# One output-projection product per attention step, folds in the last convolution step, no zero products

### What does this kernel compute?

```python
def conv_branch(b, cg, h, gate_c, w):
    return jax.nn.silu(gate_c) * (b * short_conv(cg * h, w))

def latent_attention(...):      # softmax(q k / sqrt(128)) v over 256 + 4096 keys, 8 heads of 128
    ...
        attn = jax.nn.silu(ga) * latent_attention(q, k, v, kc, vc)
        conv = conv_branch(b, cg, hh, gc, conv_w[layer])
        y = jnp.concatenate([attn, conv], axis=-1) @ w_out[layer]
        x = x + gate[:, None, :] * y
    return rms_norm(x, final_norm_g)
```

### What does the change do?

The last convolution step takes its groups in the order 1, 2, 3, 0 rather than 1, 2, 0, 3, so its SiLU comes earlier and the product with b last; the first scores wait only for the SiLU, and ScalarE asks for Exp once at the end of the convolution. Two folds are done by VectorE in the last convolution step, two at attention steps 3 and 8, and the others one at a time, every six steps, up to step 99; before, they came in runs of four from steps 4, 8, 22 and 39. The early projection starts at step 2 instead of 9 and has single products spread over the steps instead of pairs. The two products with zeros that opened the two output banks at each iteration are left out; the first product with V in each bank opens it.

```diff
+        def groups(i):
+            return (1, 2, 0, 3) if i < 7 else (1, 2, 3, 0)
-        FIRST = 9
-        fold_at = {}
-        for c, i0 in enumerate((4, 8, 22, 39)):
-            for k in range(4):
-                fold_at[i0 + k] = (c, 4 * k)
+        FIRST = 2
+        fold_at = {3: (1, 8), 8: (1, 12), 30: (2, 8), 36: (2, 12), 42: (3, 8), 48: (3, 12)}
+        for k in range(8):
+            fold_at[57 + 6 * k] = (k // 2, k % 2 * 4)
-        fill = [(n, j) for n in range(16) for j in range(4)]
+        fill = [(n, j) for n in range(16) for j in range(8)]
-            while n < len(fill) and n < (i - FIRST) * 64 // (132 - FIRST):
+            while n < len(fill) and n < (i - FIRST) * 128 // (132 - FIRST):
...
-                    for j in range(2):
-                        e.matmul(bank(4 + j, 260), zeros_bf[:], KT[:, 0, 0:260], start=True, stop=False)
...
-                                     V[:, ch, g, :], start=False, stop=ch == NCHUNK - 1 and q % 2 == 1)
+                                     V[:, ch, g, :], start=ch == 0 and q % 2 == 0, stop=ch == NCHUNK - 1 and q % 2 == 1)
...
             e.wait_ge(*act_gc("silu", 7, 1))
+            scores(0)
             e.wait_ge(*vec_cv("b", 7, 1))
-            scores(0)
...
-                    e.wait_ge(*vec_fold(c, 8 + j // 2 * 4))
-                    if n == 0 and j == 0:
-                        e.wait_ge(*vec_gate(7))
-                        e.wait_ge(*pool_mix(7))
-                    if j == 0 and n > 0:
-                        e.wait_ge(*vec_early(n - 1))
-                    for kc in (8 + 2 * j, 9 + 2 * j):
-                        r = y(blk, c, kc, 7, kc == 8, kc == 15)
-                    if j == 3:
+                    if n % 4 == 0 and j % 4 == 0:
+                        e.wait_ge(*vec_fold(c, 8 + j))
+                    if n == 0:
+                        e.wait_ge(*pool_mix(j))
+                    if j == 0:
+                        e.wait_ge(*(vec_early(n - 1) if n else vec_gate(7)))
+                    r = y(blk, c, 8 + j, 7, j == 0, j == 7)
+                    if j == 7:
                         r.then_inc(pe_early.up(n))
...
+            e.activation(out=smx[:, 3:4], in_=eps_sb[:], func=AF.Exp)
...
-            e.wait_ge(*vec_cv("b", 7, 1))
+            e.wait_ge(*vec_cv("a2", 7))
...
+                if i == 7:
+                    fold(0, 8)
+                    fold(0, 12)
```

More of the change, by code:

```diff
@@ L110, in emit @@
         ones_f = fixed("ones_f", [128, 128])
-        zeros_bf = fixed("zeros_bf", [128, 128], BF16)
         sh_bf = fixed("sh_bf", [128, 16, 2], BF16)
@@ L308, in freed @@
                 return vec_cv("uh", i)
-            g, tt = (1, 2, 0, 3)[(k - 1) // 2], (k - 1) % 2
+            g, tt = groups(i)[(k - 1) // 2], (k - 1) % 2
             if g == 1:
@@ L563, in tensor @@
                 use += 1
-                for g in (1, 2, 0, 3):
+                for g in groups(i):
                     for tt in range(2):
@@ L878, in scalar @@
                     e.wait_ge(*pe_cv(i, 3, tt))
-                    e.activation(out=sgc[:, tt * 512:tt * 512 + 512], in_=bank((use + 7 + tt) % 7),
+                    e.activation(out=sgc[:, tt * 512:tt * 512 + 512], in_=bank((use + 1 + 2 * groups(i).index(3) + tt) % 7),
                                  func=AF.Silu).then_inc(act_gc.up("silu", i, tt))
                 use += 9
+            e.activation(out=smx[:, 3:4], in_=eps_sb[:], func=AF.Exp)
             def y_root(blk):
@@ L939, in vector @@
             e.memset(ones_f[:], 1.0)
-            e.memset(zeros_bf[:], 0.0)
             e.memset(eps_sb[:], EPS).then_inc(vec_const.up("eps"))
@@ L1173, in gate, with fold @@
                 tt(gate_rows(j), bank(7, 256), gate_rows(j), ALU.add).then_inc(vec_gate.up(j))
+            def fold(c, k0):
+                e.wait_ge(*d_wo[c]("w"))
+                e.wait_ge(*vec_gate(2 * c + 1))
+                w = wo[c][:, k0:k0 + 4, :]
+                tt(w, w, gate_bc[:, c * 512:c * 512 + 512].unsqueeze(1).broadcast_to([128, 4, 512]),
+                   ALU.mult).then_inc(vec_fold.up(c, k0))
             e.wait_ge(*d_gbc())
@@ L1206, in vector @@
                     e.wait_ge(*pe_cv(i, 0, t))
-                    tt(acc2[:, s0], bank((use + 5 + t) % 7), acc_c[:, s0], ALU.mult).then_inc(vec_cv.up("b", i, t))
+                    tt(acc2[:, s0], bank((use + 1 + 2 * groups(i).index(0) + t) % 7), acc_c[:, s0], ALU.mult).then_inc(vec_cv.up("b", i, t))
                 use += 9
@@ L1230, in mix @@
                    ALU.mult).then_inc(vec_on.up("mix", it))
[L1232 to L1236, removed]
             def y_add(blk, c, b):
```

### What did one profiled run look like?

The page is one execution under the profiler, slowest core; times in us unless marked ns, Lnnn a source line. Parts: engine busy times, 40 slices in busy tenths (PEclk is TensorE's granted clock), DMA queues, the critical chain, the costliest instruction groups (busy, mean ns, idle before and its releaser), DMA issues.

```text
span 1039.2 us, 18121 instructions; the slowest of 8 cores (1026.5 to 1039.2 us)
## 1 busy us (share of the span) xinstructions
PE 933.2 (90%) x7064; PEld 525.6 (51%) x7064; DVE 368.4 (35%) x620; ACT 471.4 (45%) x646; POOL 50.6 (5%) x65
## 2 busy tenths in 40 slices
PE   0368999879678999999999999989999999999996
PEld 0234455445345444444444444656666666666652
DVE  0013024355778694222221223754111022232236
ACT  1002213534655453000000001878998888877753
POOL 2020000100000000110111111000000000000000
PEclk9658999989988999999999999899999999999998
DMA  8999995895655545956775554931110412020224
GB/s 116 162 169 163 172 167 105 144 167 127 121 102 123 122 81 110 168 98 112 122 119 89 106 93 81 171 94 52 62 59 35 158 67 82 1 82 1 83 82 162
DMA packets 25586, 112.58 MB, mean 108 GB/s; under 512 B 1952, under 2 KB 10144, under 8 KB 17952
## 3 DMA queue, kind: packets, MB, share of 16 engines
q0 software_dynamic: 15312, 78.65, 46.0%
q1 hardware_dynamic: 10192, 32.78, 9.2%
HBM read 177.48 MB, written 12.58 MB: 183 GB/s over the span
## 4 chain that ended last, share of the span: by engine, by line
PE 75%; DMA 14%; DVE 4%; ACT 4%; issue 3%; POOL 0%; DVEq 0%; ACTq 0%; another core or an unknown queue 0%; POOLq 0%
PE PS L570 22%; PE PS L349 12%; PE PS L606 10%; PE PS L621 10%; PE PS L590 10%; DMA wm<-w_mod 6%; PE PS L377 4%; PE PS L401 4%; DMA xa<-xT 3%; DMA own<-xq 3%; ACT PT L894 2%; PE PS L369 2%; DMA xctx<-ctxT 2%; DVE wo L927 1%; DVE on L930 1%
## 5 line engine op out<-in xcount | busy, mean ns | idle before, releaser
L894 ACT ACTIVATE PT<-PS,smx 128x1024 bf16<-128x1024 f32 x272 | 294.4, 1112 | 56.8 <-PE PS L590 54.1
L570 PE MATMUL PS<-own,wcv 128*128 128x512 bf16 x1024 | 228.9, 378 | 0.0
L606 PEld LDWEIGHTS PS<-V,PT 128*128 128x128 bf16 x2176 | 146.0, 98 | 58.2 <-issue 3.5
L606 PE MATMUL PS<-V,PT 128*128 128x130 bf16 x2176 | 167.0, 221 | 0.5 <-ACT PT L894 0.4
L590 PE MATMUL PS<-qT,KT 128*128 128x512 bf16 x544 | 162.8, 382 | 3.9 <-ACT PT L894 3.5
L570 PEld LDWEIGHTS PS<-own,wcv 128*128 128x128 bf16 x1024 | 98.5, 97 | 117.5
L401 PE MATMUL PS<-wkv,xa 128*128 128x512 bf16 x384 | 87.7, 387 | 0.0
L621 PE MATMUL PS<-wo,mixC 128*128 128x512 bf16 x256 | 76.6, 381 | 6.4 <-DVE xc L927 3.9
L590 PEld LDWEIGHTS PS<-qT,KT 128*128 128x128 bf16 x544 | 49.4, 98 | 54.9 <-issue 10.7
L621 PE MATMUL PS<-wo,mixA 128*128 128x512 bf16 x256 | 66.0, 379 | 0.7 <-DVE mixA L927 0.7
L401 PEld LDWEIGHTS PS<-wkv,xa 128*128 128x128 bf16 x384 | 37.6, 100 | 44.3 <-issue 3.6
(11 more groups left out here) (158 smaller groups left out, 887.2 us busy)
## 6 DMA issues: line engine op xcount, KB each, us to landing
wm<-w_mod POOLq DMA_DIRECT2D x16, 1024.0 KB, 21.0
wcv<-w_conv POOLq DMA_DIRECT2D x8, 2048.0 KB, 17.0
xa<-xT POOLq DMA_DIRECT2D x6, 2048.0 KB, 31.0
wgt<-w_gate POOLq DMA_DIRECT2D x8, 1024.0 KB, 19.4
wo<-w_out POOLq DMA_DIRECT2D x4, 2048.0 KB, 18.6
out<-xo SPq DMA_DIRECT2D x16, 512.0 KB, 3.5
own<-xq POOLq DMA_DIRECT2D x4, 1024.0 KB, 23.0
tabk<-tab SPq DMA_DIRECT2D x8, 512.0 KB, 7.3
```

The costliest lines, as they stand in the source:

```text
L570: r = e.matmul(b, w[:, kc, g, :], hT[tt][:, kc, :], start=kc == 0, stop=kc == KC - 1)
L606: r = e.matmul(o_bank(q // 2)[:, q % 2, :], PT[i % 4][:, c * 512 + q * 128:c * 512 + q * 128 + 128], V[:, ch, g, :], start=False, stop=ch ...
L894: e.activation(out=PT[i % 4][:], in_=bank2(i % 2 * 2), func=AF.Exp, scale=SM_SCALE, bias=smx[:, 2:3]).then_inc(act_exp.up(i))
```

### What were the times without the change?

| | |
|---|---|
| median of 3 runs | 1039.96 us (1039.33 to 1040.67) |
| profiled execution, its own time | 1040.81 us |
| its span on the slowest core | 1039.2 us (cores 1026.5 to 1039.2) |
| PE busy | 933.2 us (90%) |
| ACT busy | 471.4 us (45%) |
| DVE busy | 368.4 us (35%) |
| Exp of one step, ScalarE, x272 | mean 1112 ns |
| in the chain of waits: scores of a step, products with V of a step | 0.43 us, 0.45 us |
| first Exp starts | 648.62 us |
| iteration 8 starts | about 816.2 us |
| iteration 9, 838 to 861 us | PE busy 22.94 of 23.0 us |

### What did the forecast say?

It took PE and ScalarE as nearly level in the first half of attention, so only what keeps both idle could go. Terms of 1.3, 2.7, 1.5, 1.8, 3.0 and 1.5 us sum to 11.8 us: 1028.2 us, between 1022 and 1034.

### Did it help?

New time over old: 0.9919, so faster.

The changed kernel takes 1030.95 us (median of 4 runs, 1030.8 to 1033.81) against 1040.05 us before (4 runs, 1039.33 to 1040.67): a ratio of 0.9919, 95% interval 0.9901 to 0.9938, or 9.1 us less (6.4 to 10.3 us by the interval). The prediction was 1028 us, between 1022 and 1034. In some executions of any of these kernels the cores of one die run several per cent longer at a lower clock; all times here are medians of the other executions.

A forecast was written before the change was run, and what follows sets the result against it.

The forecast's parts named there:

- ScalarE and PE are nearly level in the first half: First half of attention: two steps make 2.19 us on PE against two Exp of 1.11 us; only shared idle time can go.
- single products even out PE's steps: First half of attention: evener PE steps, the last ones sharing the load, save 0.3 us in six iterations, 1.8 us.
- this danger: First half of attention: an add has only 0.88 us of other PE work to hide behind; may cost 0.1 us a unit.
- the zero products stood in the chain for 0.38 us an iteration: Each attention iteration: leaving them out saves 3.0 us in the second half and 1.5 us in the first.
- The term of the folds: Attention: breaking up the burst of four folds that holds up the add, and so PE for 2.65 us, saves 2.7 us.
- the clock of 0.89 and 0.92 in iterations 0 and 1: Iterations 0 and 1: partly explains 3.4 us of excess left without load and burst; the change doesn't act on it directly.
- The table load: Before the first Exp of attention: moving its 1.28 us into the convolution, where ScalarE is idle, saves 1.3 us.
- The feared case: After iteration 0: 12 folds each before an add, PE waiting up to 2.3 us, 27 us, about 1055 us; slower 0.04.
- products from step 2 on fill PE's gaps: Iterations 0 and 1 of attention: projection products from step 2 on fill gaps on PE, saving 1.5 us.

### Why was the prediction right in its sum and wrong in its terms?

The kernel became 9.1 us faster (1040.05 to 1030.95 us, ratio 0.9919, interval 0.9901 to 0.9938), within the forecast of 1028 us, between 1022 and 1034. **The main cause is that the folds of the gate into the output weights no longer stand in runs of four ahead of VectorE's add of an early unit of the projection.** With the folds put back in their old places (and the early projection starting at step 9 again) the kernel took 1.0012 times the time of before, so nothing of the gain was left, and the eight iterations of the first half of attention took 171.6 us for 161.5. PE then waited 4.57 us at once for an add that stood behind four folds. Part of these 10.1 us comes from the single products, which make such a wait longer; against the pairs of before, the folds' new places are worth 6.5 us by difference. In both reckonings they are the largest term. In the ledger a part is priced in the eight iterations 0 to 7 of attention unless said otherwise, by a kernel that differs from the changed one in that part; the early start is priced between two kernels with pairs, and the folds are what is left:

| part of the change | counted in the prediction | measured |
|---|---|---|
| table load of Exp moved out | 1.3 us | 1.3 us (1.28 us, ahead of the first Exp) |
| clock after the idle time at the first Exp | not counted | 1.2 us |
| folds spread | 2.7 us, one wait of PE | 6.5 us, by difference |
| early projection from step 2 | 1.5 us | 0.4 us |
| single products | 1.8 us | -3.7 us |
| no zero products | 4.5 us | 1.5 us (1.1, and 0.4 in iterations 8 to 15) |
| sum | 11.8 us | 7.2 us |

The 1.9 us between 7.2 and 9.1 us lie in the stages ahead of attention, or in the scatter of the comparison; its interval reaches down to 6.4 us. No run isolates them.

- The step "ScalarE and PE are nearly level in the first half (two Exp of 1.11 us, 2.19 us of PE), so only idle time can go" held for PE alone. Exp records overlap: three in a row, from 648.62 us on, take 3.12 us in the kernel before, so they start 1.00 us apart, and two need 2.0 us. PE is the longer of the two, with an estimated 147 us of its own work (136 steps of 0.88 us and 64 pairs of 0.43 us). The best kernels here still take 157.6 and 157.8 us, so about 10 us are left whose cause no run isolates.
- The step that failed first is "single products even out PE's steps, 0.3 us an iteration". They cost 3.7 us: with pairs put back alone, iterations 0 to 7 took 157.8 us against 161.5. Not the single products are slow but the ends of units. The next unit's first product overwrites the bank that VectorE still adds from, and now follows one step later, behind 0.88 us of other PE work. The add starts 0.18 us after the last product's end, takes 0.69 us, and the next unit's product starts 0.15 us after it, at most units: 1.02 us in all. With singles everywhere but one free step after each unit the iterations took 157.6 us. The prediction saw this danger and gave it 0.1 us for a unit; it is 3.7 us / 16 = 0.23 us on average. Where nothing else is in the way, a unit of eight steps takes 9.10 us instead of 8.83 us, and once an add fell behind the normalisation, so that PE waited 1.68 us.
- The step "the zero products stood in the chain for 0.38 us an iteration" read the chain rightly and its meaning wrongly. The 0.38 us run to the end of the second zero product, but the products with V start only 0.21 or 0.22 us after the start of the first. And both the zero products and what follows them wait for the normalisation of the iteration before. With zero products between, the products with V start 0.37 us after its end; without, 0.25 or 0.26 us in ten of the 15 openings and 0.29 to 0.35 us in three; in the other two something else came later than the normalisation. The weights of the first product are loaded 0.22 us or more after the end of the normalisation instead of 0.11 us, which takes back half or more of what the missing products gave. With the zero products put back alone the second half lost 0.4 us, not 3.0, and the first half 1.1 us, not 1.5. Why the first load comes later was not tried.
- The first product with V opens its bank in place of the zero products: only the first matmul issued to the bank carries the start flag. The Trainium skill, PSUM — Partial Sum Buffer, The four PSUM rules, names that idiom for groups on disjoint columns of a bank; the two groups of 130 columns here are such. The traces show when these products run, not what the flag does.
- The term of the folds, 2.7 us for one wait, was mis-sized. The slowest core had a second such wait, of 1.27 us in iteration 2, so 3.9 us, and on six of the eight cores PE waited 4.7 or 4.8 us. The slower clock after such a wait came on top. The prediction took the clock of 0.89 and 0.92 in iterations 0 and 1 for something that the change doesn't act on; after the change it stands at 1.00 there. On one of those six cores before the change, after 3.47 us of idle time, the timeline shows the pair at 1.01 us instead of 0.59 us and the windows show the clock:

```profile
672.50 1.01 PE L621 MATMUL PS<-wo,mixC 128*128 128x512 bf16 x2 [3.47 <-DVE xc L927]
```

```profile
core 5: us, PE busy (x) PEld busy (x) DVE busy (x) ACT busy (x) POOL busy (x), PEclk, DMA share, GB/s
...
673.70:675.00 1.30, 1.30 (x10) 0.99 (x9) 0.00 (x0) 0.48 (x1) 0.00 (x0) 0.50 0.16 60
```

- The table load was sized rightly, at 1.28 us; the Trainium skill, ScalarE: Activation LUTs, What ACT_TABLE_LOAD costs, gives about 1,283 ns for the load itself, and the trace agrees. What was missed is that with the load there PE is idle for 2.20 us instead of 0.92 us, after which it ran at half clock for about 3 us: with the old order of groups, the later first scores and the late table load put back, iteration 0 took 21.5 us instead of 20.2.
- The feared case, each spread fold standing ahead of an add (1055 us), did not come. VectorE's timeline after the change shows each later fold starting right behind an add, a normalisation, a mix (the product of an attention output with its gate) or another fold, and done before the next add.
- The step "products from step 2 on fill PE's gaps in iterations 0 and 1, 1.5 us" failed too: the early start was worth 0.4 us. With pairs, iteration 0 took 20.0 us with it and 19.4 us without; what it gave came later.

The sum came out well by luck: an overcount of 9.6 us (single products 5.5, zero products 3.0, early start 1.1) and an undercount of 5.0 us (folds 3.8, clock at the start 1.2) partly cancelled, and 1.9 us of the gain are not in the ledger.

### What carries over to other kernels?

An add that frees a PSUM bank is part of the matrix engine's schedule: leave it a whole step before the bank is used again, and never put a run of slow instructions ahead of it in the same queue; moving the folds was worth 6.5 us by difference, and one free step after each unit would be worth 3.9 us more (161.5 to 157.6 us). Work that stands in the chain just behind a wait need not be worth its time: ask whether what comes after it waits for the same event. And read the waits of several cores before a term is sized from one.

### What did the runs show of the hardware?

- The granted clock fell to 0.50 (1.2 GHz) after PE had been idle for 2.20 us and for 3.47 us, and stayed there for about 3 us. After 0.92 us it didn't fall. After 2.65 us on core 0 before the change it didn't either: the window from 684 to 688 us below has 1.00. With the old folds and single products all eight cores had a wait of 2.37 us in iteration 2; after it the clock was 0.50 on cores 1 and 7 and 1.00 on the other six. So the idle time alone doesn't decide.
- On two cores before the change (0 and 1) the mean granted clock was 0.81 for some 15 us from the end of the first eight folds on, with PE busy nearly all the time. The other six never showed it, and core 5 was no faster for that in iteration 1 (25.1 us, against 24.3 us on core 0), as it had the longer wait behind folds. No run tells its cause. No core of any of the other kernels showed it, not even with the folds put back in their old places.

```profile
core 0: us, PE busy (x) PEld busy (x) DVE busy (x) ACT busy (x) POOL busy (x), PEclk, DMA share, GB/s
...
666.00:670.00 4.00, 4.00 (x40) 2.77 (x38) 0.00 (x0) 3.45 (x5) 0.00 (x0) 0.81 1.00 181
670.00:676.00 6.00, 5.91 (x53) 3.67 (x51) 1.90 (x6) 4.49 (x5) 0.00 (x0) 0.81 1.06 194
676.00:681.00 5.00, 5.00 (x44) 3.15 (x42) 4.62 (x3) 3.79 (x4) 0.00 (x0) 0.81 0.76 172
...
684.00:688.00 4.00, 1.65 (x14) 1.07 (x15) 2.21 (x2) 1.11 (x2) 0.00 (x0) 1.00 0.35 120
```
